# A two-layer trunk with product-key experts: one 256-column gate matmul per token, sample transposes inside the last block, the root table touched early, modulation tiles in other places

**Profile.** How to read it: one execution, slowest core, us unless ns; L and a number is a source line. 1 busy time by engine, 2 the same in 40 slices (tenths; PEclk the granted TensorE clock), 3 DMA queues, 4 the chain that set the end, 5 groups by cost and what they waited for, 6 DMA issues and landing times.

```text
span 4289.7 us, 78346 instructions
## 1 busy us (share of the span) xinstructions
PE 4120.7 (96%) x30416; PEld 4003.8 (93%) x30416; DVE 2747.5 (64%) x4349; ACT 1337.7 (31%) x1967; POOL 1022.3 (24%) x793
## 2 busy tenths in 40 slices
PE   7999999899999999999989999899999999999998
PEld 3898988899999999999979899899999999999998
DVE  2268438966766626777753774597667664377776
ACT  2221323333333333333332123333333333333332
POOL 0054000000122205565310720000002221255551
PEclk9999999999999999999999999999999999999999
DMA  4443222354445558999834432215444555599994
GB/s 171 131 114 128 99 100 68 103 163 135 126 172 175 176 193 281 351 346 354 332 116 109 117 111 80 73 59 167 139 134 144 173 177 211 184 345 348 351 346 181
DMA packets 305045, 781.13 MB, mean 182 GB/s; under 512 B 36272, under 2 KB 159536, under 8 KB 302432
## 3 DMA queue, kind: packets, MB, share of 16 engines
q1 hardware_dynamic: 176640, 441.70, 31.2%
q10 hardware_dynamic: 81120, 196.10, 12.7%
q0 software_dynamic: 47104, 141.00, 9.2%
HBM read 655.79 MB, written 122.88 MB: 182 GB/s over the span
## 4 chain that ended last, share of the span: by engine, by line
PE 88%; DVE 8%; issue 1%; ACT 1%; DMA 1%; DVEq 0%; ACTq 0%; SPq 0%; POOLq 0%
PE pg L1408 18%; PE pg L1411 17%; PE pg L1409 17%; PE pm L1692 4%; PE pg L1694 4%; PE pm L1694 4%; PE pm L1693 4%; PE pg L1693 4%; PE pg L1692 4%; PE pm L1651 4%; PE pm L1454 3%; DVE pick_i L1222 1%; DVE pick_i L1214 1%; DVE score_r L1215 1%; DVE ys L1097 1%
## 5 line engine op out<-in xcount | busy, mean ns | idle before, releaser
L1408 PE MATMUL pg<-a_hi,w_hi 128*128 128x260 f32 x6400 | 1702.9, 287 | 77.2 <-DVE w_lo L912 17.1
L1409 PE MATMUL pg<-a_lo,w_hi 128*128 128x260 f32 x6400 | 1679.2, 284 | 0.4 <-issue 0.4
L912 DVE TENSOR_TENSOR w_lo<-raw,w_hi 128x1024 fp32r<-128x1024 f32 x688 | 864.4, 1258 | 1171.4 <-ACT w_hi L822 738.6
L1408 PEld LDWEIGHTS pg<-a_hi,w_hi 128*128 128x128 f32 x6400 | 1219.3, 191 | 94.8 <-issue 62.5
L1411 PE MATMUL pg<-a_hi,w_lo 128*128 128x260 f32 x6400 | 1296.6, 284 | 0.0
L1409 PEld LDWEIGHTS pg<-a_lo,w_hi 128*128 128x128 f32 x6400 | 1217.9, 190 | 0.8 <-issue 0.5
L1411 PEld LDWEIGHTS pg<-a_hi,w_lo 128*128 128x128 f32 x6400 | 993.6, 190 | 0.0
L822 ACT CAST w_hi<-raw 128x1024 fp32r<-128x1024 f32 x508 | 534.0, 1051 | 785.8 <-PE pg L1694 636.2
L529 POOL DMA_INDIRECT rows<-stream,at_v x256 | 282.7, 1104 | 771.0 <-DVE acc_tok L1340 314.7
L577 ACT ACTIVATE hid<-pg 128x260 f32<-128x260 f32 x512 | 170.7, 385 | 945.4 <-PE pg L1411 942.6
L539 POOL TENSOR_TENSOR one_j<-one_j,g_lo 128x1024 fp32r<-128x1024 f32 x98 | 186.1, 1899 | 1079.5 <-DVEq L1318 1079.5
(11 more groups left out here) (226 smaller groups left out, 5785.1 us busy)
## 6 DMA issues: line engine op xcount, KB each, us to landing
raw<-stream SPq DMA_DIRECT2D x688, 512.0 KB
hidden_dram<-hid SPq DMA_DIRECT2D x256, 196.0 KB, 3.5
gate_dram<-gate_buf ACTq DMA_DIRECT2D x14, 3584.0 KB, 11.7
hid_in<-hidden_dram ACTq DMA_DIRECT2D x64, 784.0 KB
gate_in<-gate_dram ACTq DMA_DIRECT2D x64, 784.0 KB
ada_raw<-stream ACTq DMA_DIRECT2D x80, 512.0 KB, 3.3
hid_tok<-hid SPq DMA_DIRECT2D x256, 64.0 KB, 3.5
rows<-stream,at_v POOLq DMA_INDIRECT x256
```

What stands on the lines that cost most here:

```text
L912: tt(ring(False, s), raw[:, s], ring(True, s).bitcast(F32), ALU.subtract).then_inc(lo_ready, 1)
L1408: pe.matmul(outs[h], w[0], a[h][0], start=first, stop=False)
L1409: pe.matmul(outs[h], w[0], a[h][1], start=False, stop=False)
```

**Old kernel.**

- median of three runs: 4294.23 us (4292.34 to 4297.27)
- profiled execution, its own time: 4291.41 us
- profiled execution, span: 4289.7 us
- TensorE busy: 4120.7 us, 96%
- VectorE busy: 2747.5 us, 64%
- ScalarE busy: 1337.7 us, 31%
- GpSimd busy: 1022.3 us, 24%
- chain that ended last, by engine: TensorE 88%, VectorE 8%
- step with gates, layer 0: from 1147 to 1515 us: TensorE busy 367.66 of 368 us, VectorE 234.42, ScalarE 132.05, GpSimd 91.34, granted clock 1.00, DMA engines 0.49
- one modulation tile (L1454) in the chain: 1.84 us
- from the end of the eight sums of squares to the reciprocal, layer 1: 2182.35 to 2185.18 us
- wait of the first product behind the second norm (L1408 <- a_lo): 16.4 us in two waits

**Reference program.**

```python
def one_block(xb):                       # product-key retrieval, per token block
    q = (xb @ w_query).reshape(PEER_BLOCK, PEER_HEADS, 2, D_KEY_HALF)
    s = jnp.einsum('thpk,hpnk->thpn', q, sub_keys)
    s_top, i_top = lax.top_k(s, PEER_TOPK)
    cand = s_top[:, :, 0, :, None] + s_top[:, :, 1, None, :]
    ...
    g = jax.nn.softmax(best, axis=-1)
    a = jax.nn.gelu(jnp.einsum('td,thkd->thk', xb, expert_u[idx]))
    return jnp.einsum('thk,thkd->td', g * a, expert_v[idx])

def trunk_layer(x, c, ...):
    mod = (jax.nn.silu(c) @ ada_w + ada_b)[:, None, :]
    shift1, scale1, gate1, shift2, scale2, gate2 = jnp.split(mod, 6, axis=-1)
    h = rmsnorm(x, norm_g[0]) * (1.0 + scale1) + shift1
    ...                                   # three gated branches from h @ w_in
    x = x + gate1 * (merged @ w_out)
    h2 = rmsnorm(x, norm_g[1]) * (1.0 + scale2) + shift2
    return x + gate2 * peer(h2, peer_w_query, peer_sub_keys, peer_u, peer_v), ...
```

**Change tried.** The gate part takes 7 tokens a step in 56 steps. Per token there is one matmul, whose 256 columns are the high and the low one-hot matrix side by side; the halves are no longer added in PSUM. ScalarE copies the high half to the buffer, VectorE adds the low half, and only then is the set of banks free. All four banks of `pm` serve one step. The buffer holds 28 tokens twice, so that stores alternate. The transposes of the sample rows stand in the middle of the last block of a layer. A square root of one element stands ahead of the squares of each norm but the first. The first four modulation tiles of layer 1 that are not needed at once are loaded late in layer 0 and multiplied between the sums of squares and the first products; two tiles of layer 0's end move behind the sums of its second norm. The scale of the next layer's first norm is computed later.

```diff
-GS = 8
-GB = 56
+GS = 7
+GB = 28
...
-NEXT_STEPS = tuple(range(T_BR + 24, T_O + 4))
+GAP_1, GAP_2 = T_V + 1, T_O + KC
+NEXT_STEPS = (*range(T_BR + 24, T_O + 2), GAP_2, GAP_2)
...
-    TILE_STEP |= {4 * BATCHES * _l + len(NEXT_STEPS) + n: (_l, w) for n, w in enumerate(OWN_STEPS)}
+    TILE_STEP |= {4 * BATCHES * _l + len(NEXT_STEPS) + n: (_l, w) for n, w in enumerate((GAP_1,) * 4 + OWN_STEPS[4:])}
...
-    gate_dram = nc.dram_tensor("gate_dram", (GBN, P, NBLK, GB), F32).ap()
+    gate_dram = nc.dram_tensor("gate_dram", (GBN // 2, P, NBLK // 4, 2, 4 * GB), F32).ap()
...
-        gate_buf = sb(gs, "gate_buf", [P, NBLK, GB])
+        gate_buf = sb(gs, "gate_buf", [P, 2, NBLK, GB])
...
-        counts_from_one = [mod_taken, lo_ready, *pg_free, s_prod, s_copied, *hid_out, g_out, rt_ready, rt_prod]
-        counts_from_two = [g_free, g_prod]
+        counts_from_one = [mod_taken, lo_ready, *pg_free, s_prod, s_copied, *hid_out, *g_out, g_free, rt_ready, rt_prod]
+        counts_from_two = [g_prod]
...
+        gate_parts = pm[:, :, :].rearrange("p b (t z j) -> p j z (b t)", t=2, z=2)
+
+        def gates_of(n):
+
+            m, k = divmod(n, GB // GS)
+            return gate_buf[:, m % 2, :, k * GS:(k + 1) * GS]
...
+            def prepare_roots():
+
+                act.activation(root_of_one[:, 0:1], ones[:, 0:1], ACT.Sqrt)
...
                 else:
+                    prepare_roots()
                     for n in range(KC):
                         square(l, 0, n)
-                    load_ada(l * NMOD + 4 * FIRST_BATCHES)
-                    load_ada(l * NMOD + 4 * FIRST_BATCHES + 1)
                 std(l, 0, 1.0 / D)
                 modulate(l, 0)
+                ada_after(l, GAP_1)
+                if l:
+                    for g in loads_first(l):
+                        load_ada(g)
...
                 def take_gates(n):
+                    m, k = divmod(n, GB // GS)
                     act.wait_ge(g_prod, l * NSUB + (n + 1) + 2)
-                    if n % (GB // GS) == 0:
-
-                        act.wait_ge(g_out, (l * GBN + n // (GB // GS)) * 16 + 1)
-                    t0 = n % (GB // GS) * GS
-                    for q in range(2):
-                        own.do(act.copy(gate_buf[:, :, t0 + 4 * q:t0 + 4 * q + 4],
-                                        pm[:, 2 * (n % 2) + q, :].rearrange("p (t j) -> p j t", t=4)))
-                    own.settle()
-                    act.sem_inc(g_free, 1)
-                    if n % (GB // GS) == GB // GS - 1:
-                        act.sem_inc(passed, 1)
-                        act.dma_start(gate_dram[n // (GB // GS)].rearrange("p j t -> p (j t)"),
-                                      gate_buf[:, :, :].rearrange("p j t -> p (j t)")).then_inc(g_out, 16)
+                    if k == 0:
+                        act.wait_ge(g_out[m % 2], (l * (GBN // 2) + m // 2) * 16 + 1)
+                    own.link(act.copy(gates_of(n), gate_parts[:, :, 0, 0:GS]))
+                    act.sem_inc(gate_hi_taken, 1)
+
+                def store_gates(m):
+                    act.wait_ge(g_free, l * NSUB + (m + 1) * (GB // GS) + 1)
+                    act.sem_inc(passed, 1)
+                    act.dma_start(gate_dram[m // 2][:, :, m % 2, :], gate_buf[:, m % 2].rearrange("p (g j) t -> p g (j t)", j=4)
+                                  ).then_inc(g_out[m % 2], 16)
...
                 for block in range(NBLK):
                     s = block % 4
 
+                    if G_FROM < block <= G_END:
+                        take_gates(block - G_FROM - 1)
...
-                    elif block < G_END:
-                        take_gates(block - G_FROM)
+                    if block - G_FROM - 1 in range(GB // GS, NSUB + 1, GB // GS):
+                        store_gates((block - G_FROM - 1) // (GB // GS) - 1)
...
+                    if l + 1 < DEPTH and block in (NBLK - 8, NBLK - 4):
+                        act.wait_ge(g_ready, l * 32 + (block // 4 + 1))
+                        for n in range(2):
+                            load_gap(l + 1, 2 * (block == NBLK - 4) + n)
...
+                def take_gates(n):
+                    dve.wait_ge(gate_hi_taken, l * NSUB + (n + 1))
+                    to = gates_of(n)
+                    own.link(tt(to, gate_parts[:, :, 1, 0:GS], to, ALU.add))
+                    dve.sem_inc(g_free, 1)
...
                     if G_FROM <= block < G_END - 1:
                         one_hots(block - G_FROM + 1)
+                    if G_FROM < block <= G_END:
+                        take_gates(block - G_FROM - 1)
                     split(l, T_EU + 4 + block, block % 4)
...
                     for n in range(KC):
                         square_sum(l, 0, n)
+                    ada_step(l, GAP_1)
...
-                for k in range(KC - 2, KC):
-                    square_sum(l, 1, k)
+                square_sum(l, 1, KC - 2)
+                gap = tiles_at(l, GAP_2)
+                for g in gap[0:1]:
+                    ada_tile(g)
+                square_sum(l, 1, KC - 1)
+                for g in gap[1:]:
+                    ada_tile(g)
...
                     pe.wait_ge(g_free, l * NSUB + i * 4 + (n + 1))
                     for t in range(GS):
-                        for z in range(2):
-                            mm = pe.matmul(pm[:, 2 * (n % 2) + t // 4, (t % 4) * P:(t % 4 + 1) * P], one_i[:, n % 2, t, :],
-                                           one_j[:, n % 2, z, t, :], start=z == 0, stop=z == 1)
+                        mm = pe.matmul(pm[:, t // 2, t % 2 * 2 * P:(t % 2 + 1) * 2 * P].rearrange("p (z j) -> p z j", z=2),
+                                       one_i[:, n % 2, t, :], one_j[:, n % 2, :, t, :], start=True, stop=True)
                     mm.then_inc(g_prod, 1)
...
+                def turn_samples(l):
+                    pe.wait_ge(x_upd, l * KC + 1)
+                    for d in range(KC):
+                        mm = pe.transpose(pm[:, 0, d * 32:(d + 1) * 32], acc_tok[P - 32:P, d * P:(d + 1) * P], ident[P - 32:P, P - 32:P])
+                    mm.then_inc(smp_prod, 1)
...
                     for d in UPDATE_ORDER:
+                        if last and d == UPDATE_ORDER[4]:
+                            turn_samples(l)
...
-                pe.wait_ge(x_upd, l * KC + 1)
-                for d in range(KC):
-                    mm = pe.transpose(pm[:, 0, d * 32:(d + 1) * 32], acc_tok[P - 32:P, d * P:(d + 1) * P], ident[P - 32:P, P - 32:P])
-                mm.then_inc(smp_prod, 1)
```

More of the change, by code:

```diff
@@ L72, with before, loads_first @@
     TILE_STEP |= {4 * BATCHES * _l + n: (_l - 1, w) for n, w in enumerate(NEXT_STEPS)}
-    TILE_STEP |= {4 * BATCHES * _l + len(NEXT_STEPS) + n: (_l, w) for n, w in enumerate(OWN_STEPS)}
+    TILE_STEP |= {4 * BATCHES * _l + len(NEXT_STEPS) + n: (_l, w) for n, w in enumerate((GAP_1,) * 4 + OWN_STEPS[4:])}
 assert len(OWN_STEPS) + len(NEXT_STEPS) == NMOD and sorted(TILE_STEP) == list(range(4 * FIRST_BATCHES, NMOD * DEPTH))
+RAW_TILES = [g for g in sorted(TILE_STEP) if TILE_STEP[g][1] != GAP_1]
 def tiles_at(l, w):
     return [g for g in TILE_STEP if TILE_STEP[g] == (l, w)]
+def before(g):
+    n = RAW_TILES.index(g)
+    return RAW_TILES[n - 2] if n >= 2 else None
 def loads_at(l, w):
-    return [g for g in TILE_STEP if TILE_STEP[g][0] == l and TILE_STEP.get(g - 2) == (l, w - 1)]
+    return [g for g in RAW_TILES if TILE_STEP[g][0] == l and TILE_STEP.get(before(g)) == (l, w - 1)]
+def loads_first(l):
+    return [g for g in RAW_TILES if TILE_STEP[g][0] == l and (before(g) is None or TILE_STEP[before(g)][0] < l)]
 def batches_at(l, w):
@@ L196, in build @@
         eps_t = sb(ctx, "eps_t", [P, 1])
+        root_of_one = sb(ctx, "root_of_one", [P, 1])
         own_row = sb(ctx, "own_row", [P, 1])
@@ L312, in build @@
         ada_in = [sem("ada_in0"), sem("ada_in1")]
+        gap_in = sem("gap_in")
         par_in = sem("par_in")
@@ L343, in build @@
         hid_out = [sem(f"hid_out{s}") for s in range(4)]
-        one_ready, g_prod, g_free, g_out = (sem(n) for n in ("one_ready", "g_prod", "g_free", "g_out"))
-        ghi_of_picks, one_lo_ready = sem("ghi_of_picks"), sem("one_lo_ready")
+        one_ready, g_prod, g_free = (sem(n) for n in ("one_ready", "g_prod", "g_free"))
+        g_out = [sem("g_out0"), sem("g_out1")]
+        ghi_of_picks, one_lo_ready, gate_hi_taken = sem("ghi_of_picks"), sem("one_lo_ready"), sem("gate_hi_taken")
         at_ready = sem("at_ready")
@@ L391, in build, with in_gap @@
             merged[:, :, :].rearrange("p k t -> p (k t)"), ys[:, :, :, :].rearrange("p b c t -> p (b c t)"))), last_first[:, :, :, :]]
+        gap_tiles = [t[:, 0:KC * P].rearrange("p (k m) -> p k m", k=KC) for z in range(2) for t in (
+            hid_in01[:, z].rearrange("p j t -> p (j t)"), gate_in01[:, z].rearrange("p b x -> p (b x)"))]
+        def in_gap(g):
+            return TILE_STEP.get(g, (0, 0))[1] == GAP_1
         def ada_bank(b):
-            return pm[:, 2 + b % 2]
```

(70 more changed lines are left out.)

**After the run.** Change in run time: -0.16%.

| | before | changed |
|---|---|---|
| median | 4294.23 us | 4286.81 us |
| profiled execution, span | 4289.7 us | 4286.5 us |
| TensorE busy | 4120.7 us | 4057.9 us |
| VectorE busy | 2747.5 us | 2864.9 us |

The ratio of the times is 0.9984 (95% interval 0.9977 to 0.9991): faster by 7 us, where 38 us were forecast. The time lies outside the range of 4200 to 4285 us, and the change of 0.16% is of the size (within 0.2%) to which the prediction gave a chance of 0.06.

What follows compares the result with a forecast made beforehand. TensorE was taken to bound the kernel nearly everywhere (96% busy). Savings of 10 (gates), 11 and 4 (tiles), 6 (transposes) and 5 us (roots) sum to 36 us, so 4258 us; predicted 4256 us, between 4200 and 4285 us.

Steps and rivals of the forecast that it cites:

- The gates, mechanism and saving: Gate matmuls: 392 of 256 columns replace 784 narrow ones, saving 39 us a layer; single banks come free at +7.8 us.
- The gates, size of the stall: Gate steps: late free banks delay every other step by 1.2 us, 34 us a layer, leaving 5 us a layer.
- The root table: Norms: loading the root table ahead saves 1.2 us of 2.8 us between sums and reciprocal, four times, 5 us.
- The sample transposes: Ends of layers: transposes before the last products let update and squares start sooner, about 3 us twice.
- The tiles in layer 1's wait: Layer 1's first wait: four modulation tiles fill about half of 19.3 us, a load wait goes, 11 us.
- The tiles behind the second norm of layer 0: Wait behind layer 0's second norm: two modulation tiles go into it, saving 4 us.
- Without any stall: Gate part: if the add were done without any stall, the kernel's time would be about 4190 us.
- The strongest way to slower: Gate add beside GpSimd's pass takes 2.5 us, costing 73 us a layer, about 4336 us; slower had chance 0.08.

**Why the prediction was wrong.**

**The cause of the small gain: VectorE releases the gate banks too late, and each late release costs 1.5 us.** The gate matmuls went from 784 of 128 columns to 392 of 256 columns a layer, and that alone is worth 41 us a layer (39 us were forecast): from 473 us between the first gate matmul and the first down product to 432.2 us, measured where no bank comes late. The changed kernel took 474.9 and 477.5 us. The 43 and 45 us between are VectorE's: it splits the weights, writes three one-hot matrices, and only then adds the low half and frees the only set of banks, 7.8 us after the gate matmuls began; TensorE wants it at 6.57 us. With the add put first and GpSimd's pass started behind the split, the kernel took 4202 us instead of 4287 us; with the add left out, and with it the low half of the gates, 4200 us. So the order of VectorE's work, and what GpSimd runs beside it, holds 84 us back, as much as the change of the matmuls gains (41 us twice).

The steps of the prediction, one by one:

- *The gates, mechanism and saving.* 39 us a layer from matmuls at 0.118 us, and a stall in every second step because VectorE's order frees the banks at about +7.8 us: right. Measured: 41 us, a release at +7.8 us, 54 waits in two layers. The terms of the forecast release (3.45, 3.15 and 1.1 us) add up to 7.7 us, so it was rounded up. In the two kernels without a late bank the wide matmuls start every 0.118 us, as forecast, and the narrow ones started every 0.109 us; that is 39 of the 41 us, and where the other 2 us a layer come from stays open.
- *The gates, size of the stall.* This is the term that failed by most. It was put at 1.2 us for a late step, 34 us a layer, so 5 us a layer were left. Measured were 1.5 us for a late step (two steps take 14.65 us where two in time take 13.14 us): TensorE started its gate matmuls at +8.0 us, not 7.8, against 6.57 us, not 6.6 (1.43 us), and the step behind it is 0.08 us longer too (6.65 us; the seven gate matmuls behind a wait take 1.06 instead of 0.99 us). The weight load stands still with the matmuls (70.6 us of recorded waits, 82.0 us of idle weight load). With a longer first wait of 2.5 us in each layer, and some longer ones in layer 1, it came to 43 and 45 us a layer. The gate part cost 6.3 us instead of giving 10 us: 16 of the 33 us by which the traces fell short of the sum. The other 16 or 17 us are the smaller terms below: 26 us were forecast for them, and with the gate part as before and the rest of the change left in, the kernel gained 10 us. A gain of 39 us and a loss of 34 us had been subtracted, and an error of a third of a microsecond in a step took more than the rest.
- *The root table.* An estimate of 5 us at four places. Measured: 0.1 us at two of them, nothing at a third, and 1.4 us lost at layer 1's start. The step that failed is the reading of the 2.8 us between the sums and the reciprocal: they were counted from the end of 24 of the 32 matmuls of the sums. The sums ended at 2184.21 us, 1.0 us before the reciprocal, and the load ran beside the last of them; at the second norms it does so too. With the root ahead, the load stands in front of layer 1's first square, where nothing hides it: the kernel without the four roots ahead came to layer 1's first product 1.9 us earlier (39.3 instead of 41.2 us). ScalarE took 1.28 us for a load in every place. The Trainium skill, "ScalarE: Activation LUTs", section "What ACT_TABLE_LOAD costs", gives about 1283 ns for the load itself and about 1380 ns of drain in addition. The trace agrees on the load and shows no such drain: at layer 1's second norm the load starts 0.01 us after the last square ends, and the root starts 0.02 us after the load ends. That a load is hidden when its engine would wait anyway is this trace's.
- *The sample transposes.* 3 us at two places. At the kernel's end the transposes are worth 3.0 us. Behind layer 0 no gain of theirs shows: that stretch took 1.9 us more than before (41.2 us), and with the four roots taken away and the transposes still early it took 39.3 us, as before. The step that failed is that the update and the squares would start sooner there: the cast that waits for the last products came 0.8 us later, as the transposes now stand ahead of these, and the squares and their sums alternate over two buffers, so they can't run before the last product.
- *The tiles in layer 1's wait.* 11 us, of which 8.8 us were measured (7 to 11 us, as this stretch took 361.9 to 365.4 us in seven kernels that do the same work in it, and 372.5 us before). The wait of the first product fell from 8.5 to 1.4 us, as four tiles of 1.84 us fill it, and the load wait of 3.5 us went; but a wait of 3.2 us for a weight split of VectorE came in the same stretch.
- *The tiles behind the second norm of layer 0.* 4 us, of which 2.6 us were measured. One of the two tiles stands ahead of the last sum of squares, and the root waits for that sum: 3.30 us from the last square to the root, where it was 1.95 us. So 1.35 us of the tile's 1.84 us came back on the path.
- *The start of the kernel.* It was not in the sum, and it took 2.6 us more in the changed kernel's trace. That is no effect of the change that could be shown: seven kernels with the same work there took 443.9 to 449.0 us, and the kernel before 446.0 us. The granted clock does not explain it either: from 105 to 125 us it was 0.91 before and 0.83 in the changed kernel, but also 0.83 in a kernel that took 445.7 us.

Without any stall the prediction had about 4190 us. The two kernels without one took 4202 and 4200 us: the gates gave 4 us more than forecast and the smaller terms 16 us less.

The strongest way to slower named an add of 2.5 us that reads PSUM beside GpSimd's pass. It was not so: the add took 1.09 us beside it in every step. But an instruction that reads both its inputs from SBUF, as the split and the one-hot matrices do, suffers: with the add moved ahead of the one-hots the split fell beside the pass, took 2.75 us, and the kernel took 4275 us instead of the expected 4217 us. The Trainium skill, "SBUF — State Buffer", section "Who interferes with whom", says that a VectorE instruction with two SBUF inputs contends with a GpSimd instruction that reads SBUF, and that one with a single SBUF input does not. The traces agree on both: split 1.23 to 2.75 us, one-hot 1.08 to 1.64 us, add 1.08 to 1.09 us.

Shown by runs: that the late release costs 84 us, that neither the stores nor the wide matmuls hold TensorE up, that the split beside GpSimd's pass is what the reordered kernel met, that the root ahead costs at layer 1's start and gives nothing elsewhere, that the early transposes give 3.0 us at the end and nothing that shows behind layer 0 (the last two by one trace of each kernel). Argued from the traces alone: the split of a late step's 1.5 us into 1.43 us and a slow restart, the 1.35 us of the tile ahead of the last sum, and what the tiles in layer 1's wait gave.

**What to carry to other kernels.**

When a cheaper matmul costs a second set of banks, the release of the banks becomes part of the step: write down when each engine of the release chain gets to it in its own order, against the new, shorter step. If the sum is a large gain minus a nearly equal loss, a third of a microsecond a step decides it, so the range must be as wide as that, and the order in which the releasing engine works is the first thing to change. Before an instruction of VectorE is moved, look at what GpSimd runs at the place where the others then fall.

**What the runs showed of the hardware.**

- A fp32r matmul of 256 columns is issued every 0.118 us in the two kernels where no bank comes late (116 to 121 ns in all), while two accumulated ones of 128 columns take 0.109 us each (1.74 us by 16). So a narrow one costs nearly as much as a wide one, and one wide one for two narrow ones saved 41 of 473 us a layer.
- VectorE's subtraction of 1024 columns takes 1.23 us, and 2.75 us when it starts with a GpSimd multiplication of 1.69 us. A one-hot matrix that starts while this multiplication still runs takes 1.64 instead of 1.08 us. The add with one input in PSUM is not slowed (1.08 to 1.09 us).
- Stores in pieces of 448 bytes raised the packets under 512 bytes from 36,272 to 151,184 and the second queue's share of the DMA time from 12.7% to 14.3%, and cost no time that could be found: with them the kernel without the add took 4200 us. They did land more slowly for their size, 1792 KB in 11.0 us (median), where the kernel before landed 3584 KB in 11.7 us.
